# Last down projection by seven products: plain parts moved within a pair, weights' rests moved to VectorE, sums of the forms read from PSUM

## The edit

In a pair TensorE now takes `a`, `b`, `upper`, `lower`, `acd`, `ac`, `cd`, `abcd`, `d` (in the third pair `lower` stays last). SyncE's loads follow: a slot's `upper` or `lower` piece is replaced by `c` or `d` after its rest. The rests of the weights of the first pair's first four units stay on GpSimd, all others are on VectorE (`rest_form`). ScalarE first copies the low part of the hidden tiles into PSUM (`low_copies`), and VectorE's four sums per group read high parts from SBUF and low parts from PSUM; the weights' sums of the first pair come after all groups of forms instead of between them. The product `abcd` goes to a bank of its own, and VectorE joins it to the kept sum.

```diff
-FORMS = ("a", "b", "acd", "ac", "cd", "upper", "abcd", "d", "lower")
-FORM = {name: n for n, name in enumerate(FORMS)}
-UNITS = U_FORM + (PAIRED := KT // 2 - 1) * len(FORMS)
+PAIRED = KT // 2 - 1
+FORMS = (("a", "b", "upper", "lower", "acd", "ac", "cd", "abcd", "d"),) * 2 + (
+    ("a", "b", "upper", "acd", "ac", "cd", "abcd", "d", "lower"),)
...
-            for s, name in enumerate("abcd"):
+            for s, name in enumerate(("a", "b", "upper", "lower")):
                 sp.wait_ge(s_lo, U_DOWN1 + RING + s + 1)
                 piece_load(1, name)
             for pair in range(1, PAIRED + 1):
-                rest_made(pair, "acd")
-                sp.wait_ge(s_v, sum_ready(pair, "abcd"))
-                piece_load(pair, "lower")
-                rest_made(pair, "ac")
-                piece_load(pair, "upper")
+                rest_made(pair, "upper")
+                piece_load(pair, "c")
+                if pair < PAIRED:
+                    rest_made(pair, "lower")
+                    piece_load(pair, "d")
                 store(2 * pair - 2)
                 store(2 * pair - 1)
                 if pair < PAIRED:
-                    for name, before in (("a", "upper"), ("b", "abcd"), ("c", "d"), ("d", "lower")):
-                        rest_made(pair, before)
-                        piece_load(pair + 1, name)
+                    sp.wait_ge(s_v, sum_ready(pair, "abcd"))
+                    rest_made(pair, "ac")
+                    piece_load(pair + 1, "a")
+                    piece_load(pair + 1, "b")
+                    rest_made(pair, "abcd")
+                    piece_load(pair + 1, "upper")
+                    rest_made(pair, "d")
+                    piece_load(pair + 1, "lower" if pair + 1 < PAIRED else "d")
+                else:
+                    rest_made(pair, "ac")
+                    piece_load(pair, "lower")
...
-            for pair in range(1, PAIRED + 1):
-                for name in FORMS:
-                    u, src = form_unit(pair, name), form_source(pair, name)
-                    n = src.shape[1]
-                    pool.wait_ge(s_hi, u + 1)
-                    nc.gpsimd.tensor_tensor(wl[u % RING][:, 0:n], src, plain(wh[u % RING][:, 0:n]),
-                                            ALU.subtract).then_inc(s_lo, 1)
+            for name in ("a", "b", "upper", "lower"):
+                u, src = form_unit(1, name), form_source(1, name)
+                n = src.shape[1]
+                pool.wait_ge(s_hi, u + 1)
+                nc.gpsimd.tensor_tensor(wl[u % RING][:, 0:n], src, plain(wh[u % RING][:, 0:n]),
+                                        ALU.subtract).then_inc(s_lo, 1)
...
+            def low_copies(g):
+
+                group = T_GROUPS[g]
+                for n, (lower, right, b) in enumerate(((0, 1, n2_bank), (1, 1, t4_bank), (0, 0, n1_bank),
+                                                       (1, 0, t4_bank))):
+                    if n == 3:
+                        act.wait_ge(s_traw, 4 * g + 1)
+                    elif g:
+                        act.wait_ge(s_tlo, 4 * (g - 1) + (2, 4, 1)[n])
+                    nc.scalar.activation(t_sums(b, group), plain(h_part(group, lower, right, 1)),
+                                         ACT.Copy).then_inc(s_copied, 1)
+
...
             def last_down():
+                tiles = 3 * KT
+                low_copies(0)
                 ahead(U_DOWN1, 0, 1, DOWN)
                 round_t(0)
                 ahead(U_DOWN1, 0, 2, DOWN)
+                low_copies(1)
                 ahead(U_DOWN1, 0, 3, DOWN)
                 round_t(1)
                 ahead(U_DOWN1, 1, 0, DOWN)
+                low_copies(2)
                 round_form(1, "a")
                 round_t(2)
                 round_form(1, "b")
+                low_copies(3)
+                round_form(1, "upper")
                 round_t(3)
-                round_form(1, "acd")
-                for pair in range(1, PAIRED + 1):
-                    round_form(pair, "ac")
+                round_form(1, "lower")
+                for pair in range(1, PAIRED):
                     if pair > 1:
-                        act.wait_ge(s_x, 3 * KT + 2 * pair - 1)
+                        act.wait_ge(s_x, tiles + 2 * pair - 1)
                     else:
                         act.wait_ge(s_tlo, 4 * len(T_GROUPS))
                     keep_sum(pair, "a", kept_up[:])
+                    round_form(pair, "acd")
+                    round_form(pair, "ac")
                     round_form(pair, "cd")
+                    round_form(pair, "abcd")
                     if pair > 1:
-                        act.wait_ge(s_x, 3 * KT + 2 * pair)
+                        act.wait_ge(s_x, tiles + 2 * pair)
                     keep_sum(pair, "acd", kept_left)
-                    round_form(pair, "upper")
-                    round_form(pair, "abcd")
                     round_form(pair, "d")
+                    round_form(pair + 1, "a")
                     act.wait_ge(s_upper, pair)
                     keep_sum(pair, "cd", kept_up[:])
-                    round_form(pair, "lower")
-                    if pair < PAIRED:
-                        round_form(pair + 1, "a")
-                        round_form(pair + 1, "b")
-                        round_form(pair + 1, "acd")
+                    round_form(pair + 1, "b")
+                    round_form(pair + 1, "upper")
+                    if pair + 1 < PAIRED:
+                        round_form(pair + 1, "lower")
+                act.wait_ge(s_x, tiles + 2 * PAIRED - 1)
+                keep_sum(PAIRED, "a", kept_up[:])
+                round_form(PAIRED, "acd")
+                round_form(PAIRED, "ac")
+                round_form(PAIRED, "cd")
+                round_form(PAIRED, "abcd")
+                act.wait_ge(s_x, tiles + 2 * PAIRED)
+                keep_sum(PAIRED, "acd", kept_left)
+                round_form(PAIRED, "d")
+                round_form(PAIRED, "lower")
+                act.wait_ge(s_upper, PAIRED)
+                keep_sum(PAIRED, "cd", kept_up[:])
 
...
             def t_forms(g):
                 group = T_GROUPS[g]
 
-                def value(dst, lower, right):
-                    return nc.vector.tensor_tensor(dst, plain(h_part(group, lower, right, 0)),
-                                                   plain(h_part(group, lower, right, 1)), ALU.add)
-
-                h12, h21, t3 = t_values(group)
-                h22 = t4 = t_sums(t_bank[0], group)
-                h11 = n1 = t_sums(t_bank[1], group)
-                n2 = t_sums(t_bank[2], group)
-                link(value(h12, 0, 1))
-                link(value(h22, 1, 1))
+                def value(n, dst, lower, right, low):
+                    dve.wait_ge(s_copied, 4 * g + n + 1)
+                    nc.vector.tensor_tensor(dst, plain(h_part(group, lower, right, 0)), low,
+                                            ALU.add).then_inc(s_value, 1)
+
+                h12, h21 = t_sums(bv_sb, group), t_sums(acc_sq, group)
+                h22 = t4 = t_sums(t4_bank, group)
+                h11 = n1 = t_sums(n1_bank, group)
+                n2, t3 = t_sums(n2_bank, group), t_sums(rstd, group)
+                value(0, h12, 0, 1, n2)
+                value(1, h22, 1, 1, h22)
+                dve.wait_ge(s_value, 4 * g + 2)
                 nc.vector.tensor_tensor(t3, h22, h12, ALU.subtract).then_inc(s_traw, 1)
-                link(value(h11, 0, 0))
+                value(2, h11, 0, 0, h11)
+                dve.wait_ge(s_value, 4 * g + 3)
                 dve.wait_ge(s_traw, 4 * g + 1)
                 nc.vector.scalar_tensor_tensor(n2, t3, -1.0, h11, ALU.mult, ALU.subtract).then_inc(s_traw, 1)
                 nc.vector.tensor_tensor(n1, h11, h12, ALU.subtract).then_inc(s_traw, 1)
-                link(value(h21, 1, 0))
-                dve.wait_ge(s_traw, 4 * g + 3)
+                value(3, h21, 1, 0, t4)
+                dve.wait_ge(s_value, 4 * g + 4)
+                dve.wait_ge(s_traw, 4 * g + 2)
                 nc.vector.scalar_tensor_tensor(t4, n2, -1.0, h21, ALU.mult, ALU.subtract).then_inc(s_traw, 1)
-                for n, (form, src) in enumerate(((T3, t3), (N1, n1), (N2, n2), (T4, t4))):
-                    dve.wait_ge(s_thi, 4 * g + n + 1)
+                for form, rounded, src in ((N1, 2, n1), (N2, 3, n2), (T3, 1, t3), (T4, 4, t4)):
+                    dve.wait_ge(s_thi, 4 * g + rounded)
...
+            def rest_form(pair, name):
+                u, src = form_unit(pair, name), form_source(pair, name)
+                n = src.shape[1]
+                dve.wait_ge(s_hi, u + 1)
+                dve.wait_ge(s_lo, u)
+                nc.vector.tensor_tensor(wl[u % RING][:, 0:n], src, plain(wh[u % RING][:, 0:n]),
+                                        ALU.subtract).then_inc(s_lo, 1)
+
+            def upper_left(pair):
+                done(pair, "b")
+                dve.wait_ge(s_kept_sum, 3 * pair - 2)
```

(159 more changed lines are left out.)

## The program it belongs to

```python
def conv_glu_ffn(xn, w_up, conv_w, conv_b, w_down):
    u = causal_dwconv3(xn @ w_up, conv_w) + conv_b
    gate, up = jnp.split(u, 2, axis=-1)
    return (jax.nn.silu(gate) * up) @ w_down      # (512 x 2816) @ (2816 x 1024)
...
x = x + conv_glu_ffn(rmsnorm(x, ffn_norm[1]), w_up, conv_w, conv_b, w_down)
```

## Baseline

| what | value |
|---|---|
| time, median of 3 runs (lowest to highest) | 1130.64 us (1130.61 to 1131.02) |
| profiled execution: its time; its span | 1130.39 us; 1128.6 us |
| TensorE (matmul) busy | 1106.1 us, 98% of the span |
| VectorE busy | 689.2 us, 61% |
| ScalarE busy | 518.5 us, 46% |
| GpSimd busy | 485.0 us, 43% |
| mean granted TensorE clock | 0.992 of full speed |
| last write of `x` by VectorE begins; end of the span | 1125.57 us; 1128.6 us |

### Profiler output for the unedited kernel

How to read it: one execution, slowest core, us unless ns; L and a number is a source line. 1 busy time by engine, 2 the same in 40 slices (tenths; PEclk the granted TensorE clock), 3 DMA queues, 4 the chain that set the end, 5 groups by cost and what they waited for, 6 DMA issues and landing times.

```text
span 1128.6 us, 15763 instructions
## 1 busy us (share of the span) xinstructions
PE 1106.1 (98%) x5272; PEld 944.0 (84%) x5272; DVE 689.2 (61%) x1176; ACT 518.5 (46%) x836; POOL 485.0 (43%) x224
## 2 busy tenths in 40 slices
PE   9999999999999999999999999999999999996998
PEld 7888888888888888889999998888888888874876
DVE  6787774544545612226888889688544545498663
ACT  6233444434444332335777778455444444433331
POOL 4355435444344445444232223344444453433763
PEclk9999999999999999999999999999999999997999
DMA  7233323232222333332323223122332322222332
GB/s 263 76 111 97 115 89 98 88 112 91 95 95 75 83 101 100 88 117 85 98 77 101 85 94 94 57 94 94 112 106 80 111 93 88 77 63 70 93 95 76
DMA packets 46845, 108.21 MB, mean 96 GB/s; under 512 B 4657, under 2 KB 20273, under 8 KB 46801
## 3 DMA queue, kind: packets, MB, share of 16 engines
q1 hardware_dynamic: 44320, 103.37, 28.7%
q10 hardware_dynamic: 2480, 4.27, 1.4%
HBM read 105.48 MB, written 2.15 MB: 95 GB/s over the span
## 4 chain that ended last, share of the span: by engine, by line
PE 87%; DVE 7%; POOL 2%; DMA 2%; ACT 1%; issue 1%; DVEq 0%; SPq 0%; ACTq 0%
PE bank L1546 17%; PE bank L1548 17%; PE bank L1547 17%; PE spt L1546 5%; PE spt L1547 5%; PE spt L1548 5%; PE bank L1793 4%; PE bank L1795 4%; PE bank L1794 4%; POOL wl L623 2%; DMA raw<-w_down 2%; PE obank L1896 2%; PE spt L1878 1%; DVE raw L1310 1%; PE spt L1867 1%; PE spt L1868 1%
## 5 line engine op out<-in xcount | busy, mean ns | idle before, releaser
L592 POOL TENSOR_TENSOR wl<-raw,wh 128x1024 fp32r<-128x1024 f32 (+2 forms) x190 | 418.0, 2206 | 584.2 <-ACT wh L634 584.0
L1547 PE MATMUL bank<-xl,wh 128*128 128x512 f32 x776 | 301.9, 389 | 0.0
L1546 PE MATMUL bank<-xh,wh 128*128 128x512 f32 x776 | 301.9, 389 | 0.0
L1548 PE MATMUL bank<-xh,wl 128*128 128x512 f32 x776 | 301.9, 389 | 0.0
L634 ACT ACTIVATE wh<-raw 128x1024 fp32r<-128x1024 f32 (+2 forms) x190 | 182.8, 966 | 83.3 <-PE spt L1548 62.7
L1211 DVE TENSOR_TENSOR work<-bank,rstd 128x512 f32<-128x512 f32 x88 | 60.6, 691 | 217.7 <-PE bank L1548 217.6
L1547 PEld LDWEIGHTS bank<-xl,wh 128*128 128x128 f32 x776 | 145.7, 188 | 30.3
L1548 PEld LDWEIGHTS bank<-xh,wl 128*128 128x128 f32 x776 | 145.7, 188 | 30.2
L1546 PEld LDWEIGHTS bank<-xh,wh 128*128 128x128 f32 x776 | 145.7, 188 | 30.2
L1546 PE MATMUL spt<-both_parts,wh 128*128 128x512 f32 x324 | 127.3, 393 | 7.1 <-POOL wl L623 5.0
L1547 PE MATMUL spt<-both_parts,wh 128*128 128x512 f32 x324 | 126.8, 391 | 0.0
(11 more groups left out here) (247 smaller groups left out, 1553.4 us busy)
## 6 DMA issues: line engine op xcount, KB each, us to landing
raw<-w_up SPq DMA_DIRECT2D x88, 512.0 KB, 3.2
raw<-w_qkv SPq DMA_DIRECT2D x32, 384.0 KB, 3.4
raw<-w_down SPq DMA_DIRECT2D x20, 384.0 KB, 3.1
raw<-w_in SPq DMA_DIRECT2D x14, 512.0 KB, 3.4
raw<-w_down SPq DMA_DIRECT2D x20, 320.0 KB, 2.9
raw<-w_down SPq DMA_DIRECT2D x12, 448.0 KB, 3.4
raw<-w_out SPq DMA_DIRECT2D x8, 512.0 KB, 3.3
work<-bias_rows ACTq DMA_DIRECT2D x16, 256.0 KB, 4.0
```

Of the source, the lines that this page charges most:

```text
L592: nc.gpsimd.tensor_tensor(wl[s][:, 0:n], raw[s][:, 0:n], plain(wh[s][:, 0:n]), ALU.subtract).then_inc(s_lo, 1)
L1546: mm(dst, wh[s][:, w], hi, start=first, stop=False)
L1547: mm(dst, wh[s][:, w], lo, start=False, stop=False)
L1548: return mm(dst, wl[s][:, w], hi, start=False, stop=last)
```

## Forecast, written ahead of the run

The prediction took TensorE as the bound, idle behind other engines at the start. Gains of 11 + 3 + 3 = 17 us, less about 1 us for slower clock, gave 16 us: 1114.5 us, range 1109.5 to 1119.5.

## On the chip

Run time went down by 1.7%.

The changed kernel takes 1110.82 us (median of four runs, 1110.36 to 1111.03) against 1130.62 us before: 19.8 us less, ratio 0.9826, 95% interval 0.9809 to 0.9843. The profiled execution took 1111.03 us, its span is 1109.2 us; TensorE was busy 1100.0 us (99%), VectorE 685.6, ScalarE 526.2, GpSimd 430.3 us. The span is 19.4 us shorter than before.

A forecast was written before the change was run, and what follows sets the result against it.

The forecast's parts named there:

- `acd` starts where it did, with about 11 us already behind it: First pair: `acd` still starts near 1037 us, but with `upper` and `lower`, about 11 us of matmuls, already done.
- nine rests a pair fit on VectorE, and pairs two and three win back about 3 us each: Later pairs: VectorE's 22 to 25 us stays below TensorE's 28.3, so nearly all waits go, about 3 us each.
- 1 us lost to a slower clock after new short waits: TensorE: new short waits were expected to slow its clock, taking about 1 us off the 17 us gain.
- The other side: VectorE, doing rests in fixed order, bottlenecks at over 35 us a pair, ending near 1136 us; slower by over 0.2%: 0.04.

## Looking back

### Why the prediction was right, and where its sizes were off

**The main cause.** Before, TensorE stood idle for 4.99 us before the product `b` and 6.04 us before `acd`. Its plain parts of the first pair, 11.15 us of matmuls (from 1023.75 us to 1034.90, the start of `acd` at 1035.73 less its wait of 0.83), now stand in the time in which `c` and `d` are loaded and summed, and cost nothing there: with 42 of their 48 matmuls left out the kernel took 1111.34 us instead of 1110.82, and the product `acd` still started 19.83 us after `a` (19.75 with them). This place is only worth its price if the loads come early: the order alone, without the copies and with all rests on GpSimd, took 1123.89 us (6.9 us gained of 19.8), and `acd` started 9.12 us later than before the change.

**Forecast: `acd` starts where it did, with about 11 us already behind it.** Right. It starts 0.90 us earlier, behind 11.15 us of plain parts. The forecast did not say how much of this hangs on the copies. It named the shorter forms (the sums of hidden tiles); taking the copies back cost 10.0 us (1120.81 us), and 4.5 of these came back (by the gains over each run's own kernel before: 14.5 against 10.0) when only ScalarE's order was changed so that the roundings of `b`, `upper` and `lower` no longer stood behind those of the late forms. The late forms hurt through an in-order queue: rounding of `lower` late, its rest late, the load of `d` into its slot late, the weights' sums late, `acd` late. The rest of the 10.0 us stayed: VectorE takes its work in order too, and its first weights' sum then stood right behind its own slow forms (1032.39 us, against 1029.99 with the copies). `acd` started 2.39 us later after a wait of 4.36 us, and the granted clock was 0.83 from 1030 to 1050 us.

**Why the copies shorten the forms.** A sum of two tiles in SBUF took 2.22 us beside GpSimd's work and 0.69 us when GpSimd was idle; with its low part in PSUM it took 0.70 us beside GpSimd's work. So the copies end the forms 7.8 us earlier (the last row starts at 1023.81 us, without the copies at 1031.60). The Trainium skill says on "SBUF — State Buffer", section "Who interferes with whom", that a VectorE instruction with two SBUF inputs contends with a GpSimd instruction that reads SBUF, and that one with at most one SBUF input does not (outside the 2-port modes, which by the same page `tensor_tensor` does not have). The traces here agree: beside GpSimd's rests in the kernel before, an addition to `x` took 0.42 us from PSUM and 2.22 us from a kept sum in SBUF, and in the changed kernel, with GpSimd idle, 424 ns on average from SBUF.

**Forecast: nine rests a pair fit on VectorE, and pairs two and three win back about 3 us each.** Right in mechanism, too much for the third pair. A rest takes 1091 ns there; the forecast took 1092 from a sum of the same shape. TensorE needed 28.34 us from the first pair's `acd` to the second's (1035.73 to 1064.51, less 0.44 of wait); the estimate was 28.3. From the first `upper` on, the waits in the middle of the pairs fell from 4.97 us (1.01, 2.19 and 1.77) to 1.37 (0.44 and 0.93), and the 24 matmuls of the second pair's `upper` no longer took 7.16 us, some of them at the lower of the two clocks, but 5.5 (the changed kernel's two plain parts of that pair take 10.92 us, 1053.59 to 1064.51): together 5.3 us, where 6 were forecast. They are spread otherwise than forecast: 3.85 us in the second pair (2.19 of wait and 1.66 of clock), 0.84 in the third (1.77 less a new wait of 0.93; no slower clock had followed its wait before, the granted clock was 1.00 from 1100 to 1110 us), and 0.57 still in the first (1.01 less 0.44). With the rests back on GpSimd the kernel took 1115.03 us, with waits of 1.88, 0.28 and 3.04 us before `acd`. VectorE carries the rests: it was busy 7.3 to 8.3 of 10 us from 1050 to 1080 us, and 24.4 us from the first pair's `acd` to the second's, where 22 to 25 were forecast for a pair.

**Forecast: 1 us lost to a slower clock after new short waits.** Wrong. The new waits, of 0.19 to 1.35 us, are followed by no fall: the granted clock is 1.00 in every stretch of 10 us up to 1100 us. Instead a loss disappeared that the sum had left out: before, `acd` ran mostly at the lower clock after its wait of 6.04 us and took 4.44 us; now it takes 2.53, 1.9 us less. The product after `acd`, in the kernel before and in the changed one, begins here:

```profile
1041.07 0.39 PE L1736 MATMUL bank<-xh,wh 128*128 128x512 f32 x1
```

```profile
1038.26 0.39 PE L1831 MATMUL bank<-xh,wh 128*128 128x512 f32 x1
```

The two together, 1.0 and 1.9 us of clock, are the main reason why the forecast of 1114.5 us was 3.7 us too high. With the 0.90 us of the earlier `acd` this gives the account: 11.15 + 5.3 + 1.9 + 0.9 = 19.25 of the 19.4 us between the spans; the 16 forecast is this without 1.9 and 0.9, with 0.7 too much for the later pairs and 1.0 off for the clock, rounded.

**The other side:** VectorE as the new bottleneck at over 35 us a pair did not come; TensorE waited 0.93 us or less for its rests.

### What to carry to other kernels

When a stage starts with a chain over several engines (round, rest, load, sum), look for work of the bottleneck engine that needs nothing of the chain and put it there: here it ran for free and kept the clock up. Then look into the chain itself, also where its engines are far from busy all the time: find the in-order queue in which an early link stands behind a late, unrelated result, and move the link ahead. Where two engines slow each other on SBUF operands, one more copy on a third engine that has time (0.6 us each here) can pay for itself.

### What the runs showed of the hardware

The order and the copies together, with all rests still on GpSimd, gave 15.8 us, some 2.4 more than each alone adds up to (6.9 and 6.4). The copies alone turned two waits into one of 8.26 us, and the granted clock was 0.82 and 0.84 in the two stretches from 1020 to 1040 us; the order alone kept 5.03 and 4.12 us of waits, with 0.70 and 0.72 in the stretches from 1020 and 1040 us; with both it stayed at 1.00 there. But the clock is not the only difference: the copies moved the start of `acd` by 9.53 us in the new order (1045.75 to 1036.22) and by 6.35 us in the old (1036.63 to 1030.28). No run separates the two, so the cause of the 2.4 us stays open.

A shortened stretch of TensorE can cost clock: with the first pair's plain parts cut short, TensorE waited 7.95 us, and the following `acd` began at the lower clock (granted 0.59 from 1030 to 1040 us) and took 3.93 us instead of 2.53. The kernel was no faster than with the full work, in the first place since `acd` started no earlier.
